# Moving PSUM banks and the order of work in the head rounds of a gated DeltaNet mixer

## The diff under test

The transposed values of head g go into bank 4 + g % 2 instead of bank 6, after head g - 2 is closed, and the spread rows of head n go into bank 6 instead of bank 5 - n % 2, after that head's use of the Gram products. The decay spread of a new head waits for the placed blocks of the head before, since those are solved from bank 6. At the start of a round TensorE makes the first transposes ahead of the decay spread, ScalarE copies them ahead of the exponentials, and VectorE masks the first level's product ahead of the subtraction. VectorE's `solve` moves from the fourth level, between its mask and its update of Y, to the end of the round, right ahead of `place_base`.

```diff
--- before.py
+++ after.py
@@ -954,12 +954,10 @@
 
                     def spread_decays(n):
 
-                        if n == 1:
-                            of("intra_done", 0, 2, 2)
-                        if n > 1:
-
-                            of("k_copied", n - 2, 1, 1)
-                            of("v_scaled", n - 2, 1, 1)
+                        if n:
+
+                            of("k_copied", n - 2, 1, 1) if n > 1 else None
+                            of("base_done", n - 1, 2, 2)
                         for d in range(2):
                             for t in range(NC):
                                 last = mm(bank[:, 6 + d, ch[t]], col(F_G, d, t, n).to_broadcast([P, P]),
@@ -977,9 +975,8 @@
                     def spread_blocks(n):
 
                         of("rows_spread", n, 2, 2)
-                        if n > 2:
-                            of("head_closed", n - 3, 1, 2)
-                        mm(bank[:, 5 - n % 2, :], k_("same"), rows_at, start=True, stop=True).then_inc(S["blocks_done"], 1)
+                        of("intra_done", n, 2, 2)
+                        mm(bank[:, 6, :], k_("same"), rows_at, start=True, stop=True).then_inc(S["blocks_done"], 1)
 
                     def first_turns(g):
 
@@ -1019,19 +1016,15 @@
                     def turn_k(g, n):
                         if n is not None:
                             of("intra_done", n, 2, 2)
-                        elif g:
-                            of("k_copied", g - 1, 1, 1)
                         for t in range(NC):
                             last = turn(bank[:, 7, ch[t]], big[:, g + KC, ch[t]], ident)
                         last.then_inc(S["k_turned"], 1)
 
-                    def turn_v(g, n):
-                        if n is not None:
-                            of("intra_done", n, 2, 2)
-                        elif g:
-                            of("v_scaled", g - 1, 1, 1)
+                    def turn_v(g):
+                        if g > 1:
+                            of("head_closed", g - 2, 1, 2)
                         for t in range(NC):
-                            last = turn(bank[:, 6, ch[t]], big[:, g + 2 * KC, ch[t]], ident)
+                            last = turn(bank[:, 4 + g % 2, ch[t]], big[:, g + 2 * KC, ch[t]], ident)
                         last.then_inc(S["v_turned"], 1)
 
                     def state_keys(h, st):
@@ -1078,10 +1071,10 @@
                         last.then_inc(S["o_turned"], 1)
 
                     def delta_round(n, g, h, f):
+                        if g is not None:
+                            first_turns(g)
                         if n is not None:
                             spread_decays(n)
-                        if g is not None:
-                            first_turns(g)
                         for q in range(n_lev):
                             if h is not None and q:
                                 state_keys(h, q)
@@ -1100,7 +1093,7 @@
                             if g is not None and q == 2:
                                 turn_k(g, n)
                             if g is not None and q == 3:
-                                turn_v(g, n)
+                                turn_v(g)
                             if h is not None:
                                 outputs(h, q)
                             if g is not None and q < n_lev - 1:
@@ -1430,7 +1423,7 @@
                     def scale_v(g):
                         of("v_turned", g, 1, 1)
                         for t in range(NC):
-                            last = fn(big[:, g + 2 * KC, ch[t]], bank[:, 6, ch[t]], ACT.Copy, scale=k_root(g, t))
+                            last = fn(big[:, g + 2 * KC, ch[t]], bank[:, 4 + g % 2, ch[t]], ACT.Copy, scale=k_root(g, t))
                         last.then_inc(S["v_scaled"], 1)
 
                     def scale_new(h, st):
@@ -1459,10 +1452,10 @@
                         last.then_inc(S["o_scaled"], 1)
 
                     def delta_round(n, g, h, f):
+                        if g is not None:
+                            first_copies(g)
                         if n is not None:
                             exp_sums(n)
-                        if g is not None:
-                            first_copies(g)
                         if f is not None:
                             root_out(f)
                         for q in range(n_lev):
@@ -1948,7 +1941,7 @@
 
                         steps.link(v_.tensor_copy(solved, place))
                         of("blocks_done", n, 1, 1)
-                        rows = bank[:, 5 - n % 2, :].rearrange("p (m i j) -> p m i j", m=2 * NC, i=BASE)
+                        rows = bank[:, 6, :].rearrange("p (m i j) -> p m i j", m=2 * NC, i=BASE)
                         for i in range(1, BASE):
                             steps.link(v_.tensor_tensor(terms[:, :, 0:i + 1], rows[:, :, i, 0:i + 1], solved[:, :, 0:i + 1], ALU.mult))
                             steps.link(v_.tensor_reduce(solved[:, :, i:i + 1], terms[:, :, 0:i + 1], axis=AX_X, op=ALU.add))
@@ -2001,15 +1994,13 @@
 
                     def delta_round(n, g, h, f):
                         for q in range(n_lev):
-                            if n is not None and q == 0:
-                                subtract_sums(n)
-                                bound(n)
                             if h is not None and q:
                                 rest(h, q)
                             if g is not None:
                                 mask_p1(g, q)
-                            if n is not None and q == 3:
-                                solve(n)
+                            if n is not None and q == 0:
+                                subtract_sums(n)
+                                bound(n)
                             if n is not None and q == 1:
                                 make_m2(n)
                             if n is not None and q == 2:
@@ -2022,6 +2013,7 @@
                             if h is not None and q < NC - 1:
                                 next_state(h, q)
                         if n is not None:
+                            solve(n)
                             place_base(n, h)
 
                     dve.wait_ge(S["head_closed"], 1)
```

## The computation

```python
Gamma = jnp.exp(jnp.where(incl, G[..., :, None] - G[..., None, :], -jnp.inf))
A = jnp.where(strict, jnp.einsum('nbhcd,nbhsd->nbhcs', kb, kc) * Gamma, 0.0)
Tinv = lax.linalg.triangular_solve(eye + A, jnp.broadcast_to(eye, A.shape), left_side=True,
                                   lower=True, unit_diagonal=True)
u = jnp.einsum('nbhcs,nbhse->nbhce', Tinv, vc * bc[..., None])
w = jnp.einsum('nbhcs,nbhsd->nbhcd', Tinv, kb * jnp.exp(G)[..., None])
...
def step(S, xs_n):
    v_new = u_n - jnp.einsum('bhcd,bhde->bhce', w_n, S)
    S_next = S * jnp.exp(gl_n)[..., None, None] + jnp.einsum('bhcd,bhce->bhde', kt_n, v_new)
    o = jnp.einsum('bhcd,bhde->bhce', qd_n, S) + jnp.einsum('bhcs,bhse->bhce', in_n, v_new)
```

## Baseline

| what | value |
|---|---|
| time, median of 3 runs | 2576.74 us (2576.65 to 2581.15) |
| time of the profiled execution | 2576.65 us |
| its span | 2574.8 us |
| TensorE matmul busy | 2427.2 us (94%) |
| VectorE busy | 817.7 us (32%) |
| ScalarE busy | 523.7 us (20%) |
| GpSimd busy | 193.8 us (8%) |
| mean granted TensorE clock | 0.974 |

### One profiled run, no edit

How to read it: one execution, slowest core, us unless ns; L and a number is a source line. 1 busy time by engine, 2 the same in 40 slices (tenths; PEclk the granted TensorE clock), 3 DMA queues, 4 the chain that set the end, 5 groups by cost and what they waited for, 6 DMA issues and landing times.

```text
span 2574.8 us, 31470 instructions
## 1 busy us (share of the span) xinstructions
PE 2427.2 (94%) x12399; PEld 1976.9 (77%) x12399; DVE 817.7 (32%) x1600; ACT 523.7 (20%) x1293; POOL 193.8 (8%) x268
## 2 busy tenths in 40 slices
PE   5999999999986999899999999999999999678998
PEld 3788888864445989787888888788888868357887
DVE  4233310165305777434333102533311200741001
ACT  2111110122112444432111101211110211441001
POOL 1100000000013332000000000100000000100000
PEclk7999999999987999999999999999999999898999
DMA  8554452422210000024445624522352332023462
GB/s 269 197 175 151 163 168 87 121 81 67 66 50 0 2 1 1 17 98 138 172 147 172 193 66 133 195 83 81 116 139 68 111 98 82 1 66 114 152 179 62
DMA packets 277447, 275.53 MB, mean 107 GB/s; under 512 B 6505, under 2 KB 258019, under 8 KB 277219
## 3 DMA queue, kind: packets, MB, share of 16 engines
q1 hardware_dynamic: 256611, 198.60, 25.4%
q0 software_dynamic: 20736, 75.51, 8.3%
HBM read 273.04 MB, written 1.05 MB: 106 GB/s over the span
## 4 chain that ended last, share of the span: by engine, by line
PE 90%; DVE 4%; ACT 3%; issue 1%; DMA 1%; POOL 0%; SPq 0%; POOLq 0%; ACTq 0%; DVEq 0%
PE bank L709 31%; PE bank L854 18%; PE bank L604 13%; PE bank L874 6%; PE bank L900 3%; PE bank L1002 2%; PE bank L582 2%; PE bank L676 2%; PE bank L1146 2%; PE bank L1009 2%; PE bank L1016 1%; DMA mring<-in_w_mod 1%; ACT hs L1513 1%; PE bank L965 1%; PE bank L973 1%
## 5 line engine op out<-in xcount | busy, mean ns | idle before, releaser
L854 PE MATMUL bank<-big,ring 128*128 128x256 f32 x2112 | 458.8, 379 | 0.0
L854 PEld LDWEIGHTS bank<-big,ring 128*128 128x128 f32 x2112 | 400.4, 190 | 53.9
L709 PE MATMUL bank<-hs,ring 128*128 128x256 f32 x1584 | 378.0, 383 | 1.3 <-ACT hs L1277 1.3
L709 PEld LDWEIGHTS bank<-hs,ring 128*128 128x128 f32 x1584 | 299.7, 191 | 52.0 <-issue 11.3
L604 PE MATMUL bank<-hs,ring 128*128 128x512 f32 (+2 forms) x656 | 261.4, 561 | 0.0
L709 PE MATMUL bank<-room,big 128*128 128x256 f32 x1056 | 251.0, 381 | 0.1
L604 PEld LDWEIGHTS bank<-hs,ring 128*128 128x128 f32 (+1 forms) x656 | 124.8, 191 | 132.7 <-issue 129.3
L709 PEld LDWEIGHTS bank<-room,big 128*128 128x128 f32 x1056 | 200.5, 191 | 28.0 <-DVE room L1722 0.9
L2101 DVE TENSOR_TENSOR room<-room 128x256 f32<-128x256 f32 x70 | 29.8, 425 | 518.8 <-ACT room L1549 518.8
L468 POOL DMA_DIRECT2D mring<-in_w_mod x144 | 76.2, 530 | 1082.0 <-PE bank L582 1009.1
L874 PE MATMUL bank<-hs,ring 128*128 128x256 f32 x704 | 153.8, 382 | 1.6 <-ACT hs L1277 1.6
(11 more groups left out here) (255 smaller groups left out, 2773.4 us busy)
## 6 DMA issues: line engine op xcount, KB each, us to landing
ring<-in_ffn_w_in SPq DMA_DIRECT2D x88, 1024.0 KB, 5.0
mring<-in_w_mod POOLq DMA_DIRECT2D x144, 512.0 KB, 5.6
ring<-in_ffn_w_out SPq DMA_DIRECT2D x44, 1408.0 KB, 6.9
ring<-in_gdn_w_in SPq DMA_DIRECT2D x16, 1024.0 KB, 5.5
ring<-in_diff_w_in SPq DMA_DIRECT2D x12, 1024.0 KB, 5.1
ring<-in_gdn_w_out SPq DMA_DIRECT2D x4, 1024.0 KB, 5.2
ring<-in_diff_w_out SPq DMA_DIRECT2D x4, 1024.0 KB, 5.1
cst<-in_consts SPq DMA_DIRECT2D x1, 1344.0 KB, 9.7
```

Of the source, the lines that this page charges most:

```text
L709: last = mm(bank[:, (g0 + b) % 4, 0:LAT], w[:, k, jj * P:(jj + 1) * P], rhs[:, k, :], start=start and k == 0, stop=(k == KC // 2 - 1), ski ...
L854: last = mm(bank[:, g % 4, 0:LAT], w[:, k, :], big[:, k, cols], start=(k == 0), stop=(k == FC - 1))
```

## Timing with the edit

Run time went up by 1.1%.

The changed kernel takes 2604.43 us (median of four runs, 2601.51 to 2608.85) beside 2578.94 us for the kernel before: 25.5 us slower by the medians. By the means of all executions, which for the changed kernel lie between 2601.51 and 2612.96 us, the ratio is 1.0107 (95% interval 1.0088 to 1.0127): slower by 23 to 33 us. The forecast was 2594 us, in a range up to 2602.

The account below looks back on a forecast made before the run. TensorE was taken to bound the head rounds. Six turns at 2.4 us (14.4 us), about 1 us at the first and 1.9 at the last add 17.3 us to 2576.7: 2594 us, range 2587 to 2602.

Parts of the forecast that it names:

- The direction: Whole kernel: the change makes it slower, chance 0.93, against faster 0.04 and same 0.03.
- the late solve: Turn of a round: VectorE's solve, now behind the update of Y, ends at 904.75; TensorE idles from about 901.7 to 906.0.
- The durations after the wait: Turn, behind the wait: second transposes 906.0 to 906.5, spread to 908.3, then the first level, 2.4 us later than before.
- the six middle turns: Turns between first and last: each starts its first level 2.4 us later, 14.4 us for all six.
- The sum with the clock held: Head rounds: 14.4 us for six turns, about 1 for the first, about 1.9 for the last; together 17.3 us.
- The first turn: First turn, no update ahead of the solve: loses about 1 us because the spread no longer runs under the solve.
- The last turn: Last turn of the head rounds, without a spread: loses about 1.9 us.
- The waits that the change removes: Turn of a round: TensorE's waits of 0.43 us before the spread and 0.79 us for ScalarE's copies go in principle.
- a solve that still finished in time: Rival: solve ends within TensorE's remaining work, only 1.2 us waits go in each of seven turns, 2568 us; faster 0.04.

## Looking back

### Why the prediction was wrong

The direction and the late solve were right, the price behind the wait was not: 2594 us were forecast, 2604.4 us came. Of the 10.4 us between them, 2.2 are the kernel before, measured at 2578.9 us where the forecast started from 2576.7; the change itself cost 25.5 us by the medians, where 17.3 were forecast.

The main cause of the loss is that VectorE's solve of the diagonal blocks now stands behind its update of Y. A turn is the stretch from TensorE's last product of one round to the first level of the inversion in the next. At each steady turn, the third to the seventh of eight, TensorE idles 3.54 us until the blocks are placed, and behind that idle time its clock is down. With the solve alone put back the head rounds fell from 340.56 us to 320.64 (means of two traces each); with the solve alone moved late in the kernel before they rose by 18.9 us. The head rounds run in the traces from the first decay spread to the output projection:

| kernel | head rounds, us | median time, us |
|---|---|---|
| before | 310.0 | 2578.9 |
| changed | 340.4 and 340.7 | 2604.4 and 2605.7 |
| changed, wait filled with products nobody reads | 326.65 | 2594.7 |
| changed, solve put back between mask and update | 320.6 and 320.7 | 2595.6 and 2587.1 |
| changed, solve put back and wait filled | 312.5 | 2578.6 |
| before, solve late alone | 328.9 | 2598.3 |

- **The late solve: right.** The forecast said that the update, the solve and the placing would now follow the last level's second product, and that TensorE would stand idle for them. The trace has that order, and the idle time is 3.54 us at a steady turn, where the kernel before waited 0.43 and 0.79 us. With the clock held by products that nobody reads, a late solve costs 326.65 - 312.5 = 14.1 us of the head rounds.
- **The durations after the wait: the step that failed.** The forecast had 2.9 us from the first placed blocks to the first level, for the transposes and the spread (1.85 us), by durations from rows at granted clock 1.00, although by its own account TensorE had just been idle for nearly 4 us. A lower clock behind the wait was neither a term of its sum nor a rival. In the fourth turn of the changed kernel the two took 1.50 and 3.01 us, 4.51 together, at granted clock 0.62. So the fourth turn lasts 8.05 us, 3.94 more than before, where 2.4 were forecast, and the six middle turns together cost 23.4 us in place of 14.4. With products in the wait the same instructions took 2.88 us at clock 1.00, the six turns cost 14.0 us, and the head rounds fell from 340.56 to 326.65 us: the clock is 13.9 of the 30.5 us.
- **The sum with the clock held: close.** 17.3 us were forecast; the changed kernel with its wait filled stands 326.65 - 310.0 = 16.6 us above before in the head rounds, each of the three terms (first turn, six middle turns, last turn) within 0.5 us.
- **The first turn: mis-sized by the same step.** About 1 us was forecast for the spread that no longer runs under the first solve. The first level of the first turn came 2.8 us later in the trace, and 0.9 us later with the wait filled. The kernel before was at the lower clock there too (0.67 from 790 to 805.75 us, though the text on its profile puts the head rounds at 1.00), but its spread ran during the solve and its transposes behind that at full speed (1.26 us); in the changed kernel the transposes took 1.97 us.
- **The last turn.** 1.9 us were forecast; the first level came 2.4 us later, and ran at the lower clock itself, which took another 1.8 us in that last stretch; with the wait filled it was 1.7 us and nothing.
- **The waits that the change removes: right that they give nothing here.** The forecast let the two waits, 1.2 us a turn, vanish behind the late blocks, and gave 2568 us for a solve that still finished in time. Even with the solve put back TensorE waits 1.74 us in one piece for the blocks, since the spread that used to run in that time now stands behind the transposes; a steady turn takes 4.62 us against 4.11, and the kernel 2587 to 2596 us.
- **The new order: not free by itself.** With solve and clock both restored the kernel takes 2578.6 us, ratio 0.9998 (0.9978 to 1.0018), so the banks, the added waits and the order of spread and transposes cost nothing that the timing can tell as long as the clock holds. With the solve put back and nothing in the wait they left 10.6 us in the head rounds, 8.1 of them clock. Which of the three brings this was not tested by itself; the unbroken wait speaks for the order.

The Trainium skill, page "TensorE: Matmul & The Clock Gate", Part 1, says that the engine's clock is gated to 1.2 or 2.4 GHz by how busy it has been of late. The trace of the changed kernel agrees: granted clock 1.00 up to the 3.54 us wait, 0.62 in the 4.51 us behind it, 1.00 again after.

By the head rounds, then, 30.5 us (340.56 - 310.04) are 13.9 of clock, 14.1 of late blocks at a held clock and 2.5 of the rest. The split depends on what is put back first: the solve put back takes 19.9 us away, the clock held after that 8.1, and 2.5 are left. The timed difference, 23 to 33 us, holds the sum, but is too wide to check the parts.

### What to carry to other kernels

When a change opens an idle stretch on the engine that bounds a stage, the price can be the wait and also what the engine's clock loses behind it: 3.5 us of idle time cost 1.6 us more at the fourth turn here (4.51 against 2.88 us of work). Take durations for the work behind the new wait from rows that also stand behind such a wait. Before a serial chain of small instructions is moved on a helper engine, look who needs its end: VectorE is busy 32% of the span, and a move of 3.5 us of its work a round (917.58 to 921.06 us) cost 19.9 us over eight turns (340.56 - 320.64 us of head rounds). And look what ran in a wait before moving it behind that wait: the spread moved so left one unbroken wait, and 8.1 us of clock even with the solve in its old place.

### What the runs showed of the hardware

The lower clock also came behind waits much shorter than 3.5 us, and not each time. With the solve put back, the third to seventh turns had equal waits of 1.74 or 1.75 us: behind four of them the spread took 1.8 us, at the upper clock; in the fourth turn, in both traces, it took 3.06 and 3.26 us, at 0.56 and 0.53. The last turn shows the same between kernels: its waits of 1.74 or 1.75 and 0.69 us were followed by a first level of 3.56 and 3.43 us there, and of 2.05 us in the kernel before, with waits of 1.75 and 0.69. These runs do not show what decides it. Products whose result nobody reads kept the clock at 1.00 behind the 3.5 us wait and made the changed kernel 11 us faster. Between traces of the same code, the stretch ahead of the head rounds took 85.6 or 90.8 us, at granted clocks of 0.92 and 0.85, for no reason that these runs show.
